# Both attentions of a decoder block as one unrolled program, with split weights, a merged compressed branch and two overflow blocks in the expert loop

### What is the reference?

```
mod = silu(c) @ w_ada + b_ada
h = rmsnorm(x) * (1 + sc_m) + sh_m;  proj = h @ w_in
y_a = nsa_attention(q_a, kcmp, vcmp, kslc, vslc, kwin, vwin, sigmoid(gl_a), ...)   # 8 heads of 64, 2 kv groups
y_b = forgetting_attention(q_b, k_b, v_b, f_b + b_forget)                          # 8 heads of 64
mixed = (sigmoid(mg_a) * (y_a @ w_o_nsa) + sigmoid(mg_b) * (y_b @ w_o_fox)) @ w_out
x = x + gt_m * rmsnorm(mixed);  h2 = rmsnorm(x) * (1 + sc_f) + sh_f
out = x + gt_f * rmsnorm(hierarchical_moe(h2))        # 32 experts, top 2, blocks of 128 rows
```

### What was edited?

1. `normalise_input` leaves no `hT`. ACT writes the high part `h_hi` (fp32r) from PSUM and DVE subtracts it from PSUM into `h_lo`: two DVE operations of 128x512 per tile are new. The four chunks of modulation weights get buffers of their own, and the squares of x wait for the first DVE chain, as they write into the first chunk's buffer. The loads and clears of `w1` move to `gates_and_forget`.
2. `gates_and_forget` splits the small weights and multiplies 48 fp32r products in place of 16 f32 ones. The positional term becomes 32 one-column f32 matmuls on PE behind the last transposes; the DVE chain goes.
3. `fox` and `nsa` become `mixers`: one straight program over all eight pairs, from a `Plan` that lists 22 projection items and all units. Every item is 48 fp32r products of 512 columns from weights split by ACT and DVE; values are projected as columns too, and then transposed eight times. Two weight slots are used in turn. The first two items of the next pair are split in quarters of units 4 to 10 of a pair, the others right behind an eviction. Probabilities have four buffers. The next pair's projections are placed on PE before the last two units of the pair are finished. Key parts are evicted by half columns. In the compressed branch the keys' high and low parts stand side by side (128 columns), all eight tiles of a head are one unit (8 score matmuls, 4 transposes, two sets of products in the two partition halves), so a pair has 2 compressed units, 34 in all, in place of 48. The blank rows (now 14 stores) move to the first pair.
4. Each pair's result goes to DRAM (`ya_dram`, `yb_dram`), and `merge` loads both back at its start. The first `w_o` is loaded there too. The halves of `hT` are not split any more. PE multiplies the gate columns first and `w_o` after; reloads wait for the end of both.
5. In `experts` the loop has `N_LOOP = N_EXP + 2` blocks: the first two overflow blocks run in it. The rest stay behind.

The core of the diff:

```diff
-                    last = pe.matmul(tl[half][:, :], w[:, k, :], hT[:, k, half * 512:(half + 1) * 512],
-                                     start=(k == 0), stop=(k == ND - 1))
+                    pe.matmul(tl[half][:, :], w_hi[:, k, :], h_hi[:, k, cols], start=(k == 0), stop=False)
+                    pe.matmul(tl[half][:, :], w_hi[:, k, :], h_lo[:, k, cols], start=False, stop=False)
+                    last = pe.matmul(tl[half][:, :], w_lo[:, k, :], h_hi[:, k, cols], start=False, stop=(k == ND - 1))
...
+            for l in range(CMP_LEN):
+                last = pe.matmul(pec_ps[:, :], w1[:, l, :], pe_cols[:, l:l + 1], start=(l == 0), stop=(l == CMP_LEN - 1))
...
+            split(i - 1, (s - 1) % 2)
...
+    for n in range(plan.N):
+        if plan.opens(n + 2):
+            hook(plan.units[n + 2].pair)
+            turn(n)
+            weigh(n - 1)
+            scores(n + 2)
+            values(plan.units[n + 2].pair)
+        else:
+            if n + 2 < plan.N:
+                scores(n + 2)
+            turn(n)
+            for pair in plan.finishes(n):
+                turn_y(pair)
+            if n >= 1:
+                weigh(n - 1)
...
+        if u.br == CMP:
+            chain.link(dve.tensor_tensor(tiles, hi, a.bias_of(u).rearrange("p (i e) -> p i e", e=HD), ALU.add))
+            chain.link(dve.tensor_tensor(tiles, lo, tiles, ALU.add))
+            chain.link(dve.tensor_reduce(a.c_low[:, :], tiles, AX.X, ALU.min))
+            dve.tensor_tensor(tiles, tiles, a.c_low[:, :].unsqueeze(2).to_broadcast([P, NT, HD]), ALU.subtract
+                              ).then_inc(a.read, 1)
...
+            load_merge_weights(sp, d, None, w_o[0], 0, loaded[0])
+            for y, source in ((yaT, ya_dram), (ybT, yb_dram)):
+                sp.dma_start(y[:, :, :], source.rearrange("(k p) n -> p k n", p=P)).then_inc(y_loaded, 16)
...
-                    sp.wait_ge(multiplied, n + 1)
+                    sp.wait_ge(merged, n + 1)
...
-    LAST_DOWN = 3 * N_EXP - 1
+    N_LOOP = N_EXP + 2
+    LAST_DOWN = 3 * N_LOOP - 1
```

More of the change, by code:

```diff
@@ L407, in _ @@
         def _(dve):
[L410 to L417, removed]
+            dve.wait_ge(w_split, 1)
+            dve.tensor_tensor(w_lo[:, :, :], w[:, :, :], w_hi[:, :, :].bitcast(F32), ALU.subtract).then_inc(w_split, 1)
             dve.wait_ge(loaded, 48)
@@ L609, in turn @@
             last.then_inc(a.turned, 1)
     def weigh(n):
-        u = units[n]
-        v = operands(u)[2]
-        for who in (A, V):
-            pe.wait_ge(a.out[who], count.done(who, before[n + 1]))
-        pe.wait_ge(a.combined, u0 + n + CR_COMB - 1)
-        out = a.O[n % 2][:, 0:HD]
-        for b in range(0, u.nk, P):
-            w = min(P, u.nk - b)
-            last = pe.matmul(out, a.PT[n % 2][0:w, b:b + P], v(b // P), start=(b == 0), stop=(b + P >= u.nk))
-        last.then_inc(a.pv_done, 1)
+        u = plan.units[n]
@@ new lines, in weigh @@
+        for c in plan.chunks_of(n):
+            wait_for_chunk(pe, a, c)
+        wait(pe, a.combined, n - 1)
+        if n == plan.first[u.pair] and (u.pair < 4 or u.pair % 2 == 0):
+            for half in range(2):
+                wait_for_chunk(pe, a, plan.c_of["v", u.pair, half])
+        out, v = a.O[n % 2], a.values(u.pair)
+        if u.br == CMP:
+            for half, rows in enumerate((LOW, HIGH)):
+                for b in range(NT // 2):
+                    i = b // 2 * 4 + half * 2 + b % 2
+                    last = pe.matmul(out[:, i * HD:(i + 1) * HD], a.PT[n % 2][rows, b * P:(b + 1) * P], a.vc[rows, :],
+                                     start=True, stop=True)
+                if half == 0:
+                    last.then_inc(a.half_weighed, 1)
+                    pe.wait_ge(a.half_weighed, (u.pair - 4) * 2 + u.h + 1)
+            last.then_inc(a.weighed, 1)
+            return
@@ new lines, in weigh, with turn_y @@
+        b = u.h if u.br == FOX else BRANCH[u.br] - 1
+        for off in range(0, u.nk, P):
+            last = pe.matmul(out[:, 0:HD], a.PT[n % 2][:, off:off + P], v[:, 2 * ((u.k0 + off) // P) + b, :],
+                             start=(off == 0), stop=(off + P >= u.nk))
+        last.then_inc(a.weighed, 1)
+    def turn_y(pair):
+        pe.wait_ge(a.combined, plan.last[pair] + 1)
+        for half in range(2):
+            c = plan.c_of["y", pair, half]
+            wait_for_slot(pe, a, c)
+            for i in range(4):
+                last = pe.transpose(a.T[c % 2][:, i * P:(i + 1) * P], a.y[:, 4 * half + i, :], g.ident[:, :])
+            last.then_inc(a.turned, 1)
@@ new lines, in load_decay, with store_y @@
+            def load_decay(pair):
+                wait(sp, a.read, plan.first[pair])
+                for h in range(2):
+                    sp.dma_start(a.decay[:, h, :], fsum_dram[pair * 2 + h:pair * 2 + h + 1, :].to_broadcast([P, S])
+                                 ).then_inc(a.decayed, 16)
+            def store_y(pair):
+                rows = (yb_dram if pair < 4 else ya_dram)[pair % 4 * P:(pair % 4 + 1) * P, :]
+                for who, half in ((A, 0), (V, 1)):
+                    wait_for_chunk(sp, a, plan.c_of["y", pair, half])
+                sp.dma_start(rows, a.yT[:, :]).then_inc(a.y_stored, 16)
```

1294 lines of the change are left out of this document (706 added, 588 removed).

### What did one profiled run look like?

How to read it: one execution, slowest core, us unless ns; L and a number is a source line. 1 busy time by engine, 2 the same in 40 slices (tenths; PEclk the granted TensorE clock), 3 DMA queues, 4 the chain that set the end, 5 groups by cost and what they waited for, 6 DMA issues and landing times. The chain is left out here.

```text
span 2214.0 us, 31188 instructions
## 1 busy us (share of the span) xinstructions
PE 1918.5 (87%) x9394; PEld 1442.0 (65%) x9394; DVE 1210.7 (55%) x2116; ACT 1000.1 (45%) x1441; POOL 322.6 (15%) x629
## 2 busy tenths in 40 slices
PE   1599999999988989999999999749999999999760
PEld 0367866867877677876666644437877777777540
DVE  4723422414444144556555432268888888888535
ACT  2223423424554255542221113227777777777534
POOL 0200000101111011210000001111222222222004
PEclk9999999998899999999999999859999999999875
DMA  8110110510000000135545351148999999999716
GB/s 278 29 48 20 47 28 19 190 29 11 2 10 2 1 11 2 29 76 154 151 133 151 94 214 57 47 171 326 399 399 399 399 399 399 399 399 378 284 70 237
DMA packets 236330, 358.98 MB, mean 162 GB/s; under 512 B 27201, under 2 KB 125513, under 8 KB 236113
## 3 DMA queue, kind: packets, MB, share of 16 engines
q1 hardware_dynamic: 222802, 308.18, 40.3%
q0 software_dynamic: 7200, 26.22, 3.1%
q10 hardware_dynamic: 6240, 23.60, 2.7%
HBM read 323.33 MB, written 34.64 MB: 162 GB/s over the span
## 5 line engine op out<-in xcount | busy, mean ns | idle before, releaser
L2072 DVE TENSOR_TENSOR w_lo<-room,w_hi 128x2048 fp32r<-128x2048 f32 x102 | 232.9, 2285 | 48.2 <-ACT w_hi L1970 48.2
L1970 ACT ACTIVATE w_hi<-room 128x2048 fp32r<-128x2048 f32 x102 | 194.9, 1913 | 24.3 <-DMA room<-in_w_exp_down_dram 19.7
L2072 DVE TENSOR_TENSOR w_lo<-wup,w_hi 128x2048 fp32r<-128x2048 f32 x68 | 155.5, 2292 | 55.6 <-ACT w_hi L1970 55.6
L1970 ACT ACTIVATE w_hi<-wup 128x2048 fp32r<-128x2048 f32 x68 | 129.9, 1916 | 98.2 <-DMA wup<-in_w_exp_up_dram 75.9
L1886 PE MATMUL GP<-w_hi,xT_hi 128*128 128x512 f32 x272 | 113.2, 416 | 33.2 <-DVE xT_lo L2065 33.2
L669 ACT ACTIVATE nsa_X<-nsa_X,nsa_low 128x64 f32<-128x64 f32 (+4 forms) x192 | 115.7, 602 | 52.9 <-DVE nsa_low L696 52.6
L620 PE MATMUL nsa_O<-nsa_v,nsa_PT 128*128 128x64 f32 x1056 | 135.9, 274 | 0.0
L696 DVE CUSTOM_DVE_ANT_0 nsa_X<-nsa_S,room 128x64 f32<-128x64 f32 (+4 forms) x192 | 104.5, 545 | 56.9 <-PE nsa_S L597 34.7
L620 PEld LDWEIGHTS nsa_O<-nsa_v,nsa_PT 128*128 128x128 f32 x1056 | 133.4, 198 | 2.2 <-issue 0.8
L1917 PE MATMUL YP<-w_hi,aT_hi 128*128 128x512 f32 x272 | 112.1, 412 | 17.1 <-DVE aT_lo L2083 17.1
L662 ACT ACTIVATE nsa_PT<-nsa_T 128x512 f32<-128x512 f32 (+4 forms) x200 | 82.0, 424 | 85.2 <-PE nsa_T L608 84.8
(11 more groups left out here) (352 smaller groups left out, 4217.1 us busy)
## 6 DMA issues: line engine op xcount, KB each, us to landing
wup<-in_w_exp_up_dram SPq DMA_DIRECT2D x34, 2048.0 KB, 10.6
room<-in_w_exp_down_dram SPq DMA_DIRECT2D x34, 2048.0 KB, 11.2
wgate<-in_w_exp_gate_dram SPq DMA_DIRECT2D x17, 2048.0 KB, 11.6
room<-in_w_exp_gate_dram SPq DMA_DIRECT2D x17, 2048.0 KB, 11.6
expert_rows<-mod_ffn ACTq DMA_DIRECT2D x34, 512.0 KB, 6.2
mg_wada<-in_w_ada_dram SPq DMA_DIRECT2D x32, 512.0 KB, 3.8
mix_wq<-in_w_in_dram SPq DMA_DIRECT2D x16, 512.0 KB, 3.9
expert_rows<-room SPq DMA_DIRECT2D x16, 512.0 KB, 7.8
```

The lines of the kernel that those rows point to most:

```text
L1970: act.activation(w_hi[n][:, part], raw[:, part], ACT.Copy).then_inc(hi_done, 1)
L2072: dve.tensor_tensor(w_lo[n][:, part], raw[:, part], w_hi[n][:, part].bitcast(F32), ALU.subtract).then_inc(lo_done, 1)
```

### What were the times without the change?

| | before |
|---|---|
| median of 3 runs (lowest, highest) | 2223.57 us (2213.25, 2236.39) |
| the profiled execution's own time | 2215.74 us |
| its span | 2214.0 us |
| mean granted clock, share of full | 0.944 |
| PE busy | 1918.5 us (87%) |
| DVE busy | 1210.7 us (55%) |
| ACT busy | 1000.1 us (45%) |
| POOL busy | 322.6 us (15%) |

### Did it help?

The kernel now needs 6.4% less time.

The changed kernel takes 2083.57 us (median of 4 runs, 2083.19 to 2085.10) beside 2226.53 us for the kernel before (4 runs, 2213.25 to 2236.39): a ratio of 0.9363, 95% interval 0.9312 to 0.9414. The forecast was 2088.0. The profiled execution took 2083.19 us with a span of 2081.4, so 132.6 us of span are gone from 2214.0.

What follows compares the result with a forecast made beforehand. PE, busy 87% of 2214.0 us, was taken as the bound, with f32 heads, idle time between stages and the overflow tail to attack. Terms 8.5 + 5.2 + 3 - 38.6 - 79.3 + 10.4 - 36 = -126.8 gave about 2088 us, range 2035 to 2132.

Steps and rivals of the forecast that it cites:

- Gates: Gates' projection and positional correction: +5 us (0 to +8), from -2.3 for split products and +7.5 for the correction on PE.
- nearly their price: In gates, 64 one-column records for the correction, 13.4 us by the nearest rows, 6.7 at half price; +7.5 taken.
- Normalise: Normalise loop: +8.5 us (+5.5 to +13) for 16 new DVE subtractions, one of four taken as free.
- the start of the mixers: First projection waits for a weight split, 1.8 us, and a table load on ACT, 1.3: +3 us (+2 to +4).
- Fox: Four fox pairs, each 71.2 us in place of 80.85: -38.6 us (-30 to -45).
- the two rivals for this stage: Attention bound by its eviction, exponent and turn chain, 2112 to 2124, chance 0.24; straight program starving PE, 2160 or 2232, 0.06.
- NSA: The nsa stretch, 452.9 us in place of 532.2, with attention at 80 a pair: -79.3 us (-45 to -105).
- a clock above 0.95: Sign expected in the changed profile: nsa attention near 80 us a pair with the granted clock above 0.95.
- The rival of the chain: Attention bound by its chain of eviction, exponent and turn, not PE's work: 2112 to 2124 us, chance 0.24.
- PE dense throughout: Rival: PE without gaps, nsa attention at 71.7 us, correction at the warm price: about 2048 us, chance 0.17.
- Merge: Start of the merge waits for y's store, output weights and their split, less savings elsewhere: +10 us (+5 to +15).
- Experts: Two overflow blocks at 18.4 us each inside the loop, in place of 73.5 behind it: -36 us (-33 to -38).

Runs made afterwards that it cites:

- the first experiment: The changed kernel with the expert stage of before, 32 blocks in the loop and the two overflow blocks behind it: 2125.38 us, ratio 0.9566.

### Why the prediction came out, step by step

The total missed by 4.4 us, and the sign and the mechanism of the large terms held: split products in place of f32, pairs without a gap between them, overflow blocks in the loop. That it is so close is in part luck: the terms erred in both directions, by some 4 us in gates one way, and 6 in fox, 3 in nsa and 3 in the merge the other.

**Gates** is the step that failed: +9.5, outside its range of 0 to +8. The sum had the projection 2.3 us shorter, at 0.2273 a product. But the normalise loop, with the new subtractions on DVE, gives PE less to do than before: 19.87 of 49 us (45 to 94) against 19.47 of 40 (45 to 85). The projection of before ran at full clock from its first record; now it starts at 0.50, and 13 products cost 0.2 us more each, 2.6 in all. The correction starts as late as before, so the 2.3 us are gone. Its own 13.65 us fitted the price of 13.4 from the two records; the allowance of +7.5 for "nearly their price" was 1.6 too little. A price at full clock was taken for a stretch whose preceding work the same change thins out. That the thinner work is why the clock had fallen is read from these rows; no run tests it.

**Normalise** (+9.4 for +8.5) and **the start of the mixers** (+3.4 for +3) came out in size, but not by the parts of the sum. In normalise, DVE's first multiplications of a pair of tiles start at 56.95 and, three periods on, at 83.93, where 57.12 and 75.89 stood: 2.74 us a period more, so that on balance none of the four subtractions was free, and the last period's fall into the end, 1.4 us where 0.2 were taken. At the start of the mixers no table load stands on ACT; there DVE begins its subtractions at 133.03, behind two casts that wait for a mask from POOL.

**Fox** gained 44.6 and not 38.6, at the edge of its range: the step is 69.7 us and not 71.2. The 1.5 us to fill the pipeline and the 1.1 us of splits that show were both hidden, since PE has 69.60 of 70.00 us. Without them the sum's step would be 68.6, so the attention itself, priced at 35, took some 36.1, about the 36.25 us of PE's work in the earlier trace rows. That also settles the two rivals for this stage. The chain of evictions doesn't bind it, and 446 products a step in a program without repetition don't starve PE. The Trainium skill, "Runtime: NRT & Kernel Launch", section "Instruction fetch mechanics", has straight code streaming in ahead of use; the trace agrees with 0.4 us in 70 that aren't PE.

**NSA** gained 82 for 79, but 4.5 us of the 82 are the end of the last fox pair before (435.5 to 440.0), which stood in neither term; nsa itself came out 2 us longer than its sum. From its first score product (464.41) to the last result's store (868.02) are 403.6 us. With six projections and one compression in them taken off at 10.9 and 7.3, 330.9 are left for four attentions, where the sum had 329.3: four of 80, and 9.3 for transposes of values, fill, splits and ends. The merging is worth about 11 (12 forecast). But the sign that was named for it, a clock above 0.95, failed: 0.94 in all and 0.90 in two stretches. The price of 80 had 2 us a pair for the chain of DVE passes as a wait, and the waits are 3.4 (13.5 over four pairs); it did not have what the clock does after the wait. It stood near the truth presumably because the 83.0 us that it started from, at 0.96, held such losses already. The rival of the chain is right in part here, as DVE's passes make PE wait; but its time, 2112 and more, stayed away. The rival "PE dense throughout" (2048) had the right idea of what was there to gain: with the waits filled the kernel stands at 2062, with shorter passes and the correction moved at 2041. It didn't come true by itself since the new units bring the waits along.

**Merge** +7.7 for +10.4: PE's idle time of 12.07 us stands for the 13.5, as the output weights took 3.7 us (871.05 to 874.75) and not 6.1, and the first products at half rate cost 1.6 us and not 2.5. **Experts** -35.9 for -36: a block in the loop takes 18.4 us as before, and the first experiment shows what the two cost behind it.

### What carries over to other kernels?

When small units are merged into a long one, look at the serial work that the long one puts on another engine in one piece: the gain by the estimate came (about 11 us), but six of the eight waits behind that work were followed by products at half rate, which cost more than the waits. Price a stretch of products by what PE does ahead of it after the change, not by the rows of before. Where such a wait can't be shortened, repeating products that are harmless there is worth a try, with the same products elsewhere as the comparison.

### What did the runs show of the hardware that was not expected?

16 us of products without use, put where PE waited, made the kernel 21.5 us faster and lifted the granted clock of the attention from 0.94 to 1.00; the same amount elsewhere cost 17 us. One-column f32 products cost 0.21 us a record (64 in 13.65 us) where the clock was 0.50 (112 to 130), half of what one of 512 columns costs at full clock (0.43), so 64 of them were dearer than the DVE chain that had been hidden. PEld is busy beside them all the time (64 weight loads in 13.78 us), so a record there seems to cost what its weight load does; no run tests that, nor their price at full clock. How long such a fall lasts, or what ends it, these runs were not made to tell.
